# One slot later for the weighted sums of the selected keys, exponentials moved ahead of relus, and decode loads awaited in groups of four

### What is the reference?

```
dots  = einsum('nthd,nsd->ntsh', qi, ki) * IDX_DIM ** -0.5
score = einsum('ntsh,nth->nts', relu(dots), wi) * IDX_HEADS ** -0.5
score = where(admissible, score, -inf)
_, sel = top_k(score, 256)
s = einsum('ntkgd,ntjkd->ntkgj', q, k[sel]) * HEAD_DIM ** -0.5
p = softmax(s);  o = einsum('ntkgj,ntjkd->ntkgd', p, v[sel])
```

### Which lines change?

The slots are written out as one list. `values` of a slot's transposes moves to the end of the next slot, with one more at the very end; `out` follows it, in the second slot after the head's last transposes. On ACT, `exps` moves from the end of a slot to the place right behind `pT_out` and `out`, ahead of `relus` and `statistic`. DVE's order stays as it is. In decode, the eight semaphores of the indexer keys become two and the eight of the cross-attention caches become two: PE's waits now ask for all loads of four sequences.

```
+    in_order = [at for t in sorted(slots) for at in slots[t]]
+    turned = [(n - LOOK, g) if n >= LOOK and g < n_chunks(tile_of(n - LOOK)) else None for n, g in in_order]
...
-            for n in range(NH + LOOK):
-                for g in range(slots_of(n)):
-                    turning = n >= LOOK and g < n_chunks(tile_of(n - LOOK))
-                    if turning:
-                        turn(n - LOOK, g)
-                    if n < NH and g < n_chunks(tile_of(n)):
-                        scores(n, g)
-                    for t, k in index_share(n, g):
-                        index(t, k)
...
-                    if turning:
-                        values(n - LOOK, g)
+            for s, (n, g) in enumerate(in_order):
+                if turned_at(s):
+                    turn(*turned_at(s))
+                if n < NH and g < n_chunks(tile_of(n)):
+                    scores(n, g)
+                for t, k in index_share(n, g):
+                    index(t, k)
...
+                if turned_at(s - 1):
+                    values(*turned_at(s - 1))
+            values(*turned_at(len(in_order) - 1))
...
-                    if g == 0 and n > LOOK:
-                        out(n - LOOK - 1)
-                    for t, k in index_share(n, g):
-                        relus(t, k)
...
-                    if 1 <= n <= NH and g % 2 == 0 and g < n_chunks(tile_of(n - 1)):
-                        exps(n - 1, g // 2)
+                out_if_last(turned_at(s - 2))
+                if 1 <= n <= NH and g % 2 == 0 and g < n_chunks(tile_of(n - 1)):
+                    exps(n - 1, g // 2)
+                for t, k in index_share(n, g):
+                    relus(t, k)
...
-        i_in = [sem(f"i_in{n}") for n in range(NSEQ)]
-        c_in = [sem(f"c_in{n}") for n in range(NSEQ)]
+        i_in = [sem(f"i_in{half}") for half in range(2)]
+        c_in = [sem(f"c_in{half}") for half in range(2)]
...
-                pe.wait_ge(i_in[n], 16)
+                pe.wait_ge(i_in[n // 4], 16 * 4)
...
-                    pe.wait_ge(c_in[n], 32)
+                    pe.wait_ge(c_in[n // 4], 32 * 4)
```

More of the change, by code:

```diff
@@ L780, in attend_sparse, with turned_at @@
     place = {at: (s, len(slots[t])) for t in slots for s, at in enumerate(slots[t])}
+    in_order = [at for t in sorted(slots) for at in slots[t]]
+    turned = [(n - LOOK, g) if n >= LOOK and g < n_chunks(tile_of(n - LOOK)) else None for n, g in in_order]
+    def turned_at(s):
+        return turned[s] if 0 <= s < len(turned) else None
     def index_share(n, g):
@@ L1017, in _ @@
                 pe.matmul(OP[0][:, :], ikT[:, 0:P], ikT[:, 0:512], start=True, stop=True)
-            for n in range(NH + LOOK):
-                for g in range(slots_of(n)):
-                    turning = n >= LOOK and g < n_chunks(tile_of(n - LOOK))
-                    if turning:
-                        turn(n - LOOK, g)
-                    if n < NH and g < n_chunks(tile_of(n)):
-                        scores(n, g)
-                    for t, k in index_share(n, g):
-                        index(t, k)
-                    if asks_here(n, g):
-                        count_undone(n // HEADS + 1)
-                    if turning:
-                        values(n - LOOK, g)
+            for s, (n, g) in enumerate(in_order):
[5 more added lines that the diff above has]
+                    index(t, k)
+                if asks_here(n, g):
+                    count_undone(n // HEADS + 1)
+                if turned_at(s - 1):
+                    values(*turned_at(s - 1))
+            values(*turned_at(len(in_order) - 1))
         @block.scalar
@@ L1087, in out, with out_if_last @@
                     .then_inc(o_out, 1)
[L1089 to L1092, removed]
-                    if g == 0 and n > LOOK:
-                        out(n - LOOK - 1)
-                    for t, k in index_share(n, g):
-                        relus(t, k)
-                    for i in parts_here(n, g):
-                        if i < 4:
-                            statistic(n // HEADS + 1, i)
-                    if 1 <= n <= NH and g % 2 == 0 and g < n_chunks(tile_of(n - 1)):
-                        exps(n - 1, g // 2)
-            out(NH - 1)
+            def out_if_last(at):
+                if at and at[1] == n_chunks(tile_of(at[0])) - 1:
+                    out(at[0])
+            for s, (n, g) in enumerate(in_order):
+                if turned_at(s):
+                    pT_out(*turned_at(s))
+                out_if_last(turned_at(s - 2))
[3 more added lines that the diff above has]
+                    relus(t, k)
+                for i in parts_here(n, g):
+                    if i < 4:
+                        statistic(n // HEADS + 1, i)
+            for s in range(len(in_order) - 2, len(in_order)):
+                out_if_last(turned_at(s))
         @block.vector
@@ L1460, in _ @@
             for n in range(NSEQ):
-                sp.dma_start(ikn[:, n, :, :], by_partition(scr["page_i"], n, PAGES)).then_inc(i_in[n], 16)
+                sp.dma_start(ikn[:, n, :, :], by_partition(scr["page_i"], n, PAGES)).then_inc(i_in[n // 4], 16)
             sp.dma_start(q[:, :, :], new_slots(slice(0, P), T_AQ, T_AK)).then_inc(small_in, 16)
@@ L1466, in _ @@
             for n in range(NSEQ):
-                sp.dma_start(ck[:, n, :, :], by_partition(ins["cache_mem_k"], n, 2)).then_inc(c_in[n], 16)
-                sp.dma_start(cv[:, n, :, :], by_partition(ins["cache_mem_v"], n, 2)).then_inc(c_in[n], 16)
+                sp.dma_start(ck[:, n, :, :], by_partition(ins["cache_mem_k"], n, 2)).then_inc(c_in[n // 4], 16)
+                sp.dma_start(cv[:, n, :, :], by_partition(ins["cache_mem_v"], n, 2)).then_inc(c_in[n // 4], 16)
             sp.wait_ge(zeroed, 5)
```

### Where does the old version spend its time?

One profiled execution on the slowest core, in us unless ns is written; L12 is line 12 of the kernel. 1 busy time (PEld: TensorE's weight loads), 2 busy tenths in 40 slices (PEclk: granted clock), 3 DMA queues, 4 the chain that ended last, 5 costly groups with the idle time before them and its releaser, 6 DMA issues. The chain is left out here.

```text
span 6853.8 us, 78452 instructions
## 1 busy us (share of the span) xinstructions
PE 6011.2 (88%) x25717; PEld 3541.6 (52%) x25717; DVE 3647.1 (53%) x9535; ACT 2846.6 (42%) x6063; POOL 91.9 (1%) x172
## 2 busy tenths in 40 slices
PE   5999999999899985778888888888888888987998
PEld 2444444444666763445555555555555555643444
DVE  1111111111555556888877877777777767353554
ACT  1222222221444553455555555555555555421332
POOL 0000000000000010000000000000000000000000
PEclk8999999999999997899999999999999999888999
DMA  3111111111500003110000000000000000032443
GB/s 125 43 53 43 53 43 53 43 53 43 139 30 27 33 28 88 37 36 27 19 12 12 6 12 6 6 6 6 6 6 6 6 3 4 2 128 90 154 153 124
DMA packets 215242, 301.89 MB, mean 44 GB/s; under 512 B 38114, under 2 KB 169890, under 8 KB 213730
## 3 DMA queue, kind: packets, MB, share of 16 engines
q1 hardware_dynamic: 202514, 256.85, 11.7%
q0 software_dynamic: 12368, 40.71, 1.6%
HBM read 189.98 MB, written 120.08 MB: 45 GB/s over the span
## 5 line engine op out<-in xcount | busy, mean ns | idle before, releaser
L453 PE MATMUL t_zp<-t_w,t_xT 128*128 128x512 f32 (+1 forms) x3696 | 1442.6, 551 | 42.5 <-DVE t_w L406 42.5
L983 PE MATMUL p_SC<-p_ikT,p_iq 128*128 128x512 f32 (+3 forms) x2272 | 1117.6, 598 | 214.1 <-DVE p_mc L1123 213.8
L1010 PEld LDWEIGHTS p_OP<-p_bv,p_PT 128*128 128x128 f32 x6336 | 876.7, 202 | 587.1 <-ACT p_PT L1049 284.3
L1058 ACT ACTIVATE p_relu<-p_SC 128x512 f32<-128x512 f32 (+3 forms) x1136 | 633.7, 565 | 1074.6 <-PE p_SC L983 940.4
L453 PEld LDWEIGHTS t_zp<-t_w,t_xT 128*128 128x128 f32 x3696 | 662.2, 192 | 778.1 <-issue 735.2
L1010 PE MATMUL p_OP<-p_bv,p_PT 128*128 128x64 f32 x6336 | 871.5, 281 | 148.0 <-ACT p_PT L1049 147.9
L974 PE MATMUL p_SC<-p_bkT,p_bq 128*128 128x512 f32 (+3 forms) x1728 | 884.5, 595 | 34.4 <-DVE p_mc L1123 34.1
L983 PEld LDWEIGHTS p_SC<-p_ikT,p_iq 128*128 128x128 f32 x2272 | 439.8, 202 | 779.5 <-issue 423.3
L1123 DVE CUSTOM_DVE_ANT_0 p_S<-p_SC,p_bias 128x512 f32<-128x512 f32 (+3 forms) x864 | 554.4, 645 | 401.9 <-PE p_SC L974 328.9
L1156 DVE SCALAR_TENSOR_TENSOR p_X<-p_relu,p_iw,p_X 128x1024 f32<-128x1024 f32 (+7 forms) x546 | 608.5, 1114 | 220.5 <-ACT p_relu L1058 213.5
L288 ACT ACTIVATE t_z<-t_zp,t_rstd 128x512 f32<-128x512 f32 (+1 forms) x231 | 146.7, 635 | 1309.6 <-PE t_zp L453 1309.6
(11 more groups left out here) (250 smaller groups left out, 5307.3 us busy)
## 6 DMA issues: line engine op xcount, KB each, us to landing
scr_qkT<-t_qT SPq DMA_DIRECT2D x33, 960.0 KB, 3.7
scr_part<-w_o POOLq DMA_DIRECT2D x96, 198.0 KB, 2.2
f_part<-scr_part SPq DMA_DIRECT2D x32, 594.0 KB, 4.8
t_x<-in_x_prompt SPq DMA_DIRECT2D x32, 512.0 KB, 3.6
f_gate<-scr_gate SPq DMA_DIRECT2D x32, 512.0 KB, 7.6
f_x<-in_x_prompt SPq DMA_DIRECT2D x32, 512.0 KB, 3.3
out_y_p<-f_y POOLq DMA_DIRECT2D x32, 512.0 KB, 6.5
p_iq<-scr_qkT SPq DMA_DIRECT2D x120, 128.0 KB, 2.9
```

The lines of the kernel that those rows point to most:

```text
L453: mm = pe.matmul(zp[(NZ * p + c) % 2][:, 0:n], xT[:, p, k, :], w[:, k, a:a + n], start=(k == 0), stop=(k == KD - 1))
L983: pe.matmul(bank(ring["I", t, k])[:, 0:w], iq[:, t % 2, h, :], ikT[:, 512 * c:512 * c + w], start=True, stop=True).then_inc(s_ready, 1)
L1010: mm = pe.matmul(OP[n % 2][:, 0:HD], PT[:, m % 2, b, :], bv[:, 4 * g + b, s * HD:(s + 1) * HD], start=(g == 0 and b == 0), stop=(last and ...
L1058: act.activation(relu[:, j % 3, 512 * (c % 2):512 * (c % 2) + w], SC[r % 4][:, 0:w], ACT.Relu, scale=0.5)\
```

### What were the times without the change?

| | |
|---|---|
| time, median of 3 runs | 6894.01 us (6893.06 to 6899.02) |
| profiled execution, its own time | 6855.58 us |
| its span (first to last instruction) | 6853.8 us |
| busy, of the span | PE 6011.2 us (88%), DVE 3647.1 us (53%), ACT 2846.6 us (42%) |
| `attend_sparse` in the span | from about 2565 to 6016 us |
| `attend_sampled` | from 6016 to about 6270 us |

### What did the forecast say?

Neither PE nor DVE was taken as full in tiles 1 to 29, each waiting for the other, with ACT's order making PE wait. Terms summed to -167: 6855.58 to 6688.6, plus 38.4 to the median, 6727, range 6630 to 6820.

### Faster or slower?

The kernel now needs 3.3% less time.

The changed kernel takes 6669.51 us (6665.23 to 6672.07, four runs), the kernel before 6895.66 in the same job: a ratio of 0.9671, 95% interval 0.9656 to 0.9687, or 226 us less. The prediction said 6727, within 6630 to 6820. The profiled execution took 6669.09 us (span 6667.2), 186.5 us less than that of before, where the sum of the terms said 167.

The account below looks back on a forecast made before the run.

Parts of the forecast that it names:

- Waits for ACT, -114: Tiles 1 to 29: PE's waits of `values` and `turn` for ACT go, gaining 114 us, bounds 57 to 217.
- eight tenths of the 142: Tiles 1 to 29: share taken as gain of the 142 us of PE's ACT waits that DVE could use, 114 us.
- Clock, -40: Tiles 1 to 29: fewer PE waits for ACT leave less time at the low clock, gaining 40 us of 0 to 93.
- Relus behind exponentials, +30: Slots with both: relus start later behind late or blocked exponentials, costing 30 us of 0 to 136.
- slower: First slots of 192 heads: exponentials blocked on DVE's maximum hold relus, then PE and DVE; 6966 us at 1.4 each; chance 0.07.
- `out`, +4: Tiles 0 to 3: DVE's `inverse` may wait for a copy and an `out` in one slot, costing 4 us of 0 to 22.
- Tail, -26: Tail's 16 slots of 3.56 us: PE need not wait for the copy, gaining 26 us, between 16 and 36.
- Tile 30, -24: Tile 30, 139.0 us against tile 31's 110.0 with as many slots: without waits for ACT it gains 24 of at most 29.
- the share of 57%: Part of tile 30's low-clock loss, 7.9 of 13.9 us, taken as real and applied to tiles 1 to 29, giving 106 us.
- Decode, +3: Head of decode: PE awaits four loads instead of the first, costing 3 us of 1 to 4; nothing at the cross-attention's loads.
- Swallowed: Every stop of PE for ACT returns as a longer stop for DVE; only 49 us gained, 6845 us; chance 0.19.
- more comes back: All 217 us of PE's waits for ACT go, with 80 us of clock; 343 us gained, 6551 us; chance 0.12.

Follow-up runs that it names:

- the repeated kernel: The kernel before run once more, unchanged: 6894.02 us, ratio 0.9986, its times in two groups, 6863.7 to 6875.4 and 6892.5 to 6905.8.
- the pair with short counts: Kernel before and changed kernel, each with seven of eight counts over half the row and the slow search off: 6665.4 and 6382.43 us.

### Why was the prediction right, and where its number was off?

- **The step that failed** is "I carry that difference over to the result": 38.4 us between the profiled execution of before and its median. I took it for something that belongs to every timed run. It is decode's clock: by their times most runs of before (six of ten of the repeated kernel) have the long decode, 272 us in its profile; the execution profiled first had 237.7, and the changed kernel's runs all lie within 7 us, with 240.3 in the profile. So nothing had to be added; it is 38.4 of the 57.5 us. Without it the sum, 6688.6, is 19 us from the median.
- **Waits for ACT, -114.** The idle time of PE fell by 87 us. The mechanism holds: 198 us went, 110 came back through DVE, which the pair with short counts ties to DVE's work. If relus cost nothing, eight tenths of the 142 were too many; six (85) would have met it. The marks at the end of the prediction, under 80 us grown or at least 150, did not fit this term, which itself let 103 come back (217 less 114).
- **Clock, -40.** PE's busy time in these tiles fell by 43 us. Part of that may be the shorter slots that tile 31 shows at the full clock (below); the two are not told apart. The mark was a clock above 0.95; the row shows 0.95. ACT's share of PE's waits was 217 of 465 rather than of 431, which left out the 33.8 us of `scores`.
- **Relus behind exponentials, +30.** Against the order of before it does not show. The exponentials do wait for the maximum, 88.0 us, and the relus behind them wait too: one started at 2823.96 whose product was there at 2821.17. The Trainium skill ("TensorE: Matmul & The Clock Gate", Architectural detail: the array is 16x 32x32, not 1x 128x128) says that ACT's queue is strictly first in, first out; the trace agrees. But DVE, which reads the relus, is the engine they waited for, and it waits less for relus than before. That is the rival *slower*, with a net price near nought, since the other order of relus costs as much as it saves.
- **`out`, +4.** No wait of DVE for `out` shows in the changed kernel, and the first heads of tile 0 are 3 us shorter.
- These four made -120 of the sum; the stretch gave -135.7. A price of relus or of `out` would stand in the same idle time of PE, so its 87 us answer to three terms together, -80. Split into 27 us too many for the waits and 34 that were not there, if those two cost nothing, the errors cancel by luck. The other 9 us are the clock and the first heads.
- **Tail, -26.** 34.0, near the upper bound of 36: PE is never stopped, so the slots run at the full clock, as the row of tile 31 had it. Taking the middle between the two clocks was the error.
- **Tile 30, -24.** 17.7. There `values` still waits five times, 9.9 us, for a copy, up to 3.9 us each, so the mark of 115 us was missed (121.3).
- **Tile 31**, not in the sum, gave 7.3, which is 48 slots of 2.14 us in the place of 2.30. The prediction read it as the cost of a slot when nothing stops PE; but each slot was 0.16 us longer than it had to be, presumably by `values` right behind its own copy, although no wait is listed. From `turn` to `turn` it is 5905.41 to 5907.70 before and 5752.46 to 5754.61 with the change. So the 7.9 us that the clock was said to cost in tile 30, and the share of 57% taken from it, rest on a row that was not undisturbed.
- **Decode, +3.** 3.4, and nothing at the second wait. Decode's other 2.6 us stand in the kernel with the old waits too.
- *Swallowed* was 56% true of the waits; *more comes back* did not happen.

Open is why the changed kernel gets the high clock in decode: its four times, and the five with decode's old waits, show no second group. PE ran its tail at 1.00 until shortly before, where before it ran at 0.53; but `values` later alone has the same tail, 22.5 us at 1.00, and its times still go from 6687.1 to 6736.4, with a decode of 272.4 us in its profile. And one of the four times of the change with relus ahead of exponentials, 6706.4, lies 33 us above their median; whether by decode is not shown, since that execution was not profiled. The tail's clock alone does not decide it.

### What carries over to other kernels?

When the order of an engine off the path makes the bound engine wait, count for each wait how long the engine that is next in line would itself have been idle; here 44% of the removed waits were gained, 62% with that engine a tenth lighter. A profiled execution that differs from the timed ones by more than their scatter has to be placed in a stage, by profiling the same kernel twice, before the difference is carried anywhere. Giving the waiting engine the work of the slot before, as `values` here, removed the whole row, the tail's stops and their low clock, and was worth 160 us alone; making the exponentials that `turn` waits for earlier was worth 104 alone. Two such gains must not be added: each part here also shortened the other's wait.

### What did the runs show of the hardware?

A stage can have two lengths in one and the same program: decode takes 236 to 241 us or 270 to 272 us, by whether the granted clock of its first 75 us is 0.50 throughout or, in the two rows of before, 0.93 and 0.87; the kernel before fell into either. With eight products on zeros during a wait of 11 us none of ten times lay in the upper group, and 14 of 15 of the kernel before beside it did: 36 us by the medians (6898.14 to 6862.28). With the changed order and decode's old waits they make the kernel of the shortest median, 6661.86 us, among those that do all the counts.
